# Every second load of weights moved from SyncE's queue to ScalarE's, in a two-block transformer kernel on one core

## Chip, cores and metric

One Trainium2 chip (trn2), one NeuronCore. The metric is the device time of one execution in microseconds (us); smaller is better.

## What is computed

Two blocks of two layers each, in fp32, on 256 tokens of width 1024. Every layer is a mixer and a feed-forward part, and almost all of its work is in products of the activations with large weight matrices. The first block, cut to its products:

```
for layer in range(DEPTH):                      # DEPTH = 2
    h = rmsnorm(x, attn_norm_g[layer])
    proj = h @ w_in[layer]                      # 1024 x 8208
    gm_u, gm_v, ssm_z, ssm_xbc, ssm_dt, da_q, da_k, da_v, gates = split_cols(proj, IN_SIZES)
    ...                                         # spatial gating, state-space scan, differential attention
    merged = (g[:, :, 0] * (y_a @ w_branch_a[layer]) + g[:, :, 1] * (y_b @ w_branch_b[layer])
              + g[:, :, 2] * (y_c @ w_branch_c[layer]))
    x = x + merged @ w_out[layer]
    h = rmsnorm(x, ffn_norm_g[layer])
    up = causal_dwconv(h @ ffn_w_up[layer], ffn_conv_w[layer], ffn_conv_b[layer])     # 1024 x 5632
    gate, val = jnp.split(up, 2, axis=-1)
    x = x + (jax.nn.silu(gate) * val) @ ffn_w_down[layer]                             # 2816 x 1024
```

The second block has the same shape with a pooling branch, a dilated attention, its own weights (w_in_2, w_up_2, w_down_2, ...) and a last norm.

## The kernel before

The weights go through the core in 312 groups, in one fixed order that all engines share. A group is at most 128 partitions x 2048 fp32 numbers (1 MB): eight k-tiles of 256 columns or four of 512. The list GROUPS holds them, and q is a group's number in it: XBC0 to XBC5 are q = 0 to 5, then QK0 to QK3 (6 to 9), V, Z, GV, GU, the gates GA, GB, GC, the branches BA, BB, BC, then OUT, UP0 to UP21 and DN0 to DN11, 78 groups a layer in each block.

Each group passes four stages:

- SyncE loads it into slot q % 5 of w_raw (`load`). It first waits until TensorE has finished group q-5, which used the slot: group_done starts at LOW = 5, so `wait_ge(group_done, q + 1)` says that groups 0 to q-5 are done. For the first groups all slots are free.
- ScalarE copies it, rounded, into slot q % 3 of w_hi (`high_part`, L424). It waits for the load and until TensorE has finished group q-3.
- VectorE subtracts and writes the rest into slot q % 5 of w_low, front half and back half (`low_part`, L412 and L416). Of three groups GpSimd makes the back half.
- TensorE makes three products for each pair (high x high, high x low, low x high) (`wide_products` L656 to L658, `proj_double` L717 and L728, `products` L644; for XBC2 to XBC5 of the first layer `high_first`, L828 to L833, which begins with the high part alone).

ScalarE and VectorE call `split_behind(b, i, n)` once a group: having done their share of group n's results, they make the parts of group n+3. The rest of their work (norms, convolution, scan, softmax, activations) stands in the same in-order streams, so a wait in one of them holds all that is behind it. In the first layer of block 1, ScalarE's stream around n = 0 and 1 is: high part of XBC3, four ACTIVATEs that open the convolution of XBC0 and XBC1 (L1234), high part of XBC4, the silu of XBC0 (L1296), and so on.

SyncE's stream holds all loads of weights in the order of q, and between them the small loads: the step weights (L485), the rows and tri behind group 6, amask, rope and the mixer's parameters behind group 7, and after DN5 of each layer the next gains (`next_gains`, L502), for which SyncE waits until the layer's own gains have been used.

Of the kernel before, what the change touches and what calls it, by code (L numbers as in the profile page):

```python
# [42 lines left out]
def build_program(nc, t_in, out):  # L43
# [17 lines left out]
    LOW, HIGH = 5, 3  # L61
# [80 lines left out]
    with ctx:  # L142
# [3 lines left out]
        def sem(name):  # L146
            return ctx.enter_context(nc.semaphore(name))


        raw = nc.alloc_sbuf_tensor_at("w_raw", [P, LOW, SLOT], f32, offset=-(-nc.sbuf_base // 32) * 32)  # L150
# [87 lines left out]
        w_loaded = [sem(f"w_loaded{n}") for n in range(LOW)]  # L238
        w_hi, w_lo_front, w_lo_back, group_done = sem("w_hi"), sem("w_lo_front"), sem("w_lo_back"), sem("group_done")
# [24 lines left out]
        GROUPS = [(b, i, n, g) for b in (1, 2) for i in range(LAYERS) for n, g in enumerate(PASS[b, i])]  # L264

        def at_group(b, i, n):

            return BASE[b] + i * NG[b] + n
# [4 lines left out]
        def splits(b, i, n):  # L273
            q = at_group(b, i, n) + HIGH
            return [q] if q < len(GROUPS) and q not in LATE else []
# [29 lines left out]
        def first_tile_count(q):  # L305

            return sum(o["form"] in "WD" and o["closes"] > 0 for _, _, _, o in GROUPS[:q + 1])

        def loaded_count(q):

            return 16 * sum(2 if GROUPS[p][3]["kind"] == "UP" and GROUPS[p][3]["n"] < 2 else 1 for p in range(q % LOW, q + 1, LOW))
# [11 lines left out]
        def group_view(t, slot, g):  # L323
            return t[:, slot, 0:g["kt"] * g["cols"]].rearrange("p (k n) -> p k n", k=g["kt"])


        def weight_source(b, i, g):
# [11 lines left out]
            def of(name, k0, k1, c0):  # L339
                return C[name][lay, k0:k1, c0:c0 + c].rearrange("a (k p) n -> p (a k) n", p=P)  # L340
# [13 lines left out]
                return C["w_pool_2"][lay, n, :, :].rearrange("a (k p) n -> p (a k) n", p=P)  # L354
            return of("w_in_2", 0, D, dict(PU=0, Q=1024, K=2560)[kind] + 256 * n)

        RESIDUES, CLASS = 4, S // 4

        def by_residue(tokens):
# [59 lines left out]
        def high_part(act, q):  # L419

            g = GROUPS[q][3]
            act.wait_ge(w_loaded[q % LOW], loaded_count(q))
            act.wait_ge(group_done, q - HIGH + 1 + LOW)
            act.activation(group_view(whi, q % HIGH, g), group_view(raw, q % LOW, g), ACT.Copy).then_inc(w_hi, 1)  # L424
# [38 lines left out]
        def _(sp):  # L463
            def load(b, i, n, source):
                q = at_group(b, i, n)
                sp.wait_ge(group_done, q + 1)
                sp.sem_inc(loads_cleared, 1)
                place = group_view(raw, q % LOW, GROUPS[q][3])
                if isinstance(source, list):
                    for h, part in enumerate(source):  # L470
                        sp.dma_start(place[:, :, 256 * h:256 * h + 256], part).then_inc(w_loaded[q % LOW], 16)
                else:
                    sp.dma_start(place, source).then_inc(w_loaded[q % LOW], 16)
# [54 lines left out]
            for i in range(LAYERS):  # L528
                for n, g in enumerate(PASS[1, i]):
                    if (i, n) not in ((0, 0), (0, 1), (0, 2)):  # L530
                        load(1, i, n, weight_source(1, i, g))
                    if i == 0:
                        if n == 4:
                            step_weights_in(0)
                        elif n == 6:
                            row_params(0)
                            sp.dma_start(tri[:, :], C["c_tri"]).then_inc(const_in, 16)
                        elif n == 7:
                            sp.dma_start(amask[:, :], C["c_amask"]).then_inc(const_in, 16)
                            sp.dma_start(rope[:, :, :, :].rearrange("p a b c -> p (a b c)"), C["c_rope"]).then_inc(const_in, 16)  # L540
                            mixer_params(0)
                        elif n == 8:
                            bias_store()
                    if i + 1 < LAYERS and g["name"] == "UP4":
                        scan_params(i + 1)
                    if i + 1 < LAYERS and g["name"] == "UP8":
                        mixer_params(i + 1)
                    if g["name"] == "DN5":
                        next_gains(1, i)
            sp.wait_ge(step("bias_stored"), 32)  # L550
            sp.sem_inc(loads_cleared, 1)
            for i in range(LAYERS):
                for n, g in enumerate(PASS[2, i]):
                    load(2, i, n, weight_source(2, i, g))
                    if g["name"] == "DN5":
                        next_gains(2, i)
                    if g["name"] in BIAS_AT:
                        bias_loads(sp, i, BIAS_AT[g["name"]])
# [564 lines left out]
        def _(act):  # L1123
            A = nc.scalar.activation

            def split_behind(b, i, n):
                for q in splits(b, i, n):
                    high_part(act, q)

            def split_late(b, i, name):  # L1130
                high_part(act, at_group(b, i, at_name[b][name]))
# [1308 lines left out]
```

## Time and profile before

| | |
|---|---|
| median of 3 runs | 1810.42 us (1809.36 to 1811.85) |
| the profiled execution | 1810.67 us |
| its span, first to last instruction | 1808.6 us |
| TensorE (PE) busy | 1798.4 us, 99% |
| VectorE (DVE) busy | 1390.0 us, 77% |
| ScalarE (ACT) busy | 1043.1 us, 58% |
| GpSimd (POOL) busy | 19.3 us, 1% |
| granted TensorE clock, mean | 0.998 |
| moved by DMA | 327.99 MB, mean 181 GB/s |
| packets' time in SyncE's queue (q1) | 61.2% of 16 DMA engines |
| packets' time in ScalarE's queue (q10) | 0.1% |

The busy share of an engine is of the whole span. It does not tell which engine waits for which: that stands in the views of waits and in the timelines. All times inside the execution count from the start of the span. Instructions that issue a DMA belong to an engine's sequencer (SPq, ACTq) and are not counted as busy.

### The profile page before, as it was taken

Reading aid. Unit: us, or ns where it says so; the run is one execution under the profiler, and the core shown is the slowest. Engines: PE = TensorE matmul, PEld = TensorE weight load, DVE = VectorE, ACT = ScalarE, POOL = GpSimd, SP = SyncE. Lnnn points to the kernel's source line nnn. Section 1 sums busy time; section 2 is a strip of 40 time slices with the busy share of each in tenths; the row PEclk is TensorE's granted clock in tenths of the full one; section 3 lists DMA queues with packets and bytes.
Section 4 is the critical chain, followed back from the end, with each engine's and each line's share of the span. In section 5 each row is a group of like instructions: output and inputs, shape, how many; then the busy total and the mean of one; then the engine's idle time right before and its main releaser. Section 6 shows DMA issues by size and latency. Waiting matters only on the chain.

```text
span 1808.6 us, 25852 instructions
## 1 busy us (share of the span) xinstructions
PE 1798.4 (99%) x10122; PEld 1565.9 (87%) x10122; DVE 1390.0 (77%) x2056; ACT 1043.1 (58%) x1291; POOL 19.3 (1%) x45
## 2 busy tenths in 40 slices
PE   9999999999999999999999999999999999999998
PEld 8888889888988888898888888898889888889887
DVE  7978887997697887799867756679957765578974
ACT  6657646775564874577644456555544456556543
POOL 2000000000000000000000000000000000000000
PEclk9999999999999999999999999999999999999999
DMA  9976555655988665555555565555556566555553
GB/s 227 205 164 156 174 184 189 202 193 184 181 164 167 159 176 181 168 187 187 198 180 192 178 191 184 181 169 191 191 179 196 178 196 187 175 180 184 192 181 105
DMA packets 254960, 327.99 MB, mean 181 GB/s; under 512 B 25908, under 2 KB 169536, under 8 KB 254840
## 3 DMA queue, kind: packets, MB, share of 16 engines
q1 hardware_dynamic: 254576, 326.00, 61.2%
q8 instruction: 80, 1.31, 0.3%
q14 instruction: 40, 0.33, 0.1%
q10 hardware_dynamic: 264, 0.35, 0.1%
HBM read 325.23 MB, written 1.09 MB: 180 GB/s over the span
## 4 chain that ended last, share of the span: by engine, by line
PE 97%; DVE 2%; DVEq 1%; issue 0%; ACT 0%; POOL 0%; ACTq 0%; POOLq 0%
PE psum L717 21%; PE psum L656 16%; PE psum L658 15%; PE psum L657 15%; PE psum L728 11%; PE psum L644 7%; PE psum L763 5%; DVEq L1591 1%; PE psum L865 1%; DVE xbc L1712 0%; PE psum L947 0%; PE psum L1099 0%; PE psum L1079 0%; PE psum L1086 0%; PE psum L667 0%; PE psum L1077 0%
## 5 line engine op out<-in xcount | busy, mean ns | idle before, releaser
L424 ACT ACTIVATE w_hi<-w_raw 128x2048 fp32r<-128x2048 f32 (+2 forms) x309 | 574.2, 1859 | 284.8 <-PE psum L658 247.0
L412 DVE TENSOR_TENSOR w_low<-w_raw,w_hi 128x1024 fp32r<-128x1024 f32 (+1 forms) x310 | 375.0, 1210 | 229.0 <-ACT w_hi L424 221.2
L656 PE MATMUL psum<-w_hi,act 128*128 128x512 f32 x1248 | 492.6, 395 | 0.2 <-DVE w_low L416 0.2
L658 PE MATMUL psum<-w_hi,act 128*128 128x512 f32 x1248 | 486.4, 390 | 0.0
L657 PE MATMUL psum<-w_low,act 128*128 128x512 f32 x1248 | 486.0, 389 | 0.0
L717 PE MATMUL psum<-act,w_hi 128*128 128x512 f32 x1664 | 391.5, 390 | 0.0
L717 PEld LDWEIGHTS psum<-act,w_hi 128*128 128x128 f32 x1664 | 307.9, 188 | 62.0 <-DVE xbc L2307 0.4
L416 DVE TENSOR_TENSOR w_low<-w_raw,w_hi 128x1024 fp32r<-128x1024 f32 (+2 forms) x307 | 360.7, 1175 | 0.0
L658 PEld LDWEIGHTS psum<-w_hi,act 128*128 128x128 f32 x1248 | 234.2, 188 | 49.6
L656 PEld LDWEIGHTS psum<-w_hi,act 128*128 128x128 f32 x1248 | 234.5, 188 | 48.4 <-ACT gates L1217 0.8
L657 PEld LDWEIGHTS psum<-w_low,act 128*128 128x128 f32 x1248 | 234.6, 188 | 46.2
L728 PEld LDWEIGHTS psum<-act,w_low 128*128 128x128 f32 x1664 | 208.7, 191 | 5.5
L728 PE MATMUL psum<-act,w_low 128*128 128x256 f32 x1664 | 210.6, 283 | 0.0
L644 PE MATMUL psum<-act,w_hi 128*128 128x256 f32 x704 | 128.8, 285 | 0.0
L644 PEld LDWEIGHTS psum<-act,w_hi 128*128 128x128 f32 x704 | 109.5, 191 | 1.0 <-issue 0.3
L1712 DVE SCALAR_TENSOR_TENSOR tmp<-tmp,cols 128x255 f32<-128x255 f32 x216 | 94.8, 480 | 11.9 <-issue 6.5
L644 PE MATMUL psum<-act,w_low 128*128 128x256 f32 x352 | 99.5, 283 | 0.0
L1188 ACT ACTIVATE act<-tmp 128x512 fp32r<-128x512 f32 x76 | 47.6, 627 | 75.6 <-DVE tmp L1620 34.3
L763 PE MATMUL psum<-act,w_hi 128*128 128x256 f32 x448 | 82.7, 286 | 0.3
L1428 ACT ACTIVATE tmp<-tmp 128x512 f32<-128x512 f32 x44 | 27.8, 632 | 92.4 <-DVEq L2101 69.9
L763 PEld LDWEIGHTS psum<-act,w_hi 128*128 128x128 f32 x448 | 69.9, 191 | 2.4 <-DVE act L1612 1.7
L644 PEld LDWEIGHTS psum<-act,w_low 128*128 128x128 f32 x352 | 67.4, 191 | 0.0
(286 smaller groups left out, 1583.3 us busy)
## 6 DMA issues: line engine op xcount, KB each, us to landing
w_raw<-in_w_in SPq DMA_DIRECT2D x121, 1024.0 KB, 6.1
w_raw<-in_ffn_w_up SPq DMA_DIRECT2D x40, 1024.0 KB, 5.1
w_raw<-in_w_up SPq DMA_DIRECT2D x40, 1024.0 KB, 5.1
w_raw<-in_ffn_w_down SPq DMA_DIRECT2D x16, 1024.0 KB, 5.6
w_raw<-in_w_down SPq DMA_DIRECT2D x16, 1024.0 KB, 5.1
w_raw<-in_w_branch_b SPq DMA_DIRECT2D x8, 1024.0 KB, 5.0
w_raw<-in_w_out SPq DMA_DIRECT2D x8, 1024.0 KB, 5.0
w_raw<-in_w_a SPq DMA_DIRECT2D x8, 1024.0 KB, 5.4
```

Of the source, the lines that this page charges most:

```text
L412: dve.tensor_tensor(lo[:, 0:cut, :], of[:, 0:cut, :], hi[:, 0:cut, :], ALU.subtract).then_inc(w_lo_front, 1)
L416: dve.tensor_tensor(lo[:, cut:, :], of[:, cut:, :], hi[:, cut:, :], ALU.subtract).then_inc(w_lo_back, 1)
L424: act.activation(group_view(whi, q % HIGH, g), group_view(raw, q % LOW, g), ACT.Copy).then_inc(w_hi, 1)
L644: last = mm(o, held, moved, start=start and k == ks[0] and m == 0, stop=stop and k == ks[-1] and m == 2, skip_group_check=shared)
L656: mm(o, xh, hi[:, k, :], start=g["opens"] and k == 0, stop=False)
L657: mm(o, xh, lo[:, k, :], start=False, stop=False)
L658: last = mm(o, xl, hi[:, k, :], start=False, stop=g["closes"] > 0 and k == g["kt"] - 1)
L717: last = mm(o, hi[:, k, f], both[:, g["tile"] + k, :, :], start=k == 0 and not low_first, stop=k == g["kt"] - 1 and low_first, skip_group_ ...
L728: last = mm(o[:, 1, :], lo[:, k, f], ahi[:, g["tile"] + k, :], start=k == 0 and low_first, stop=k == g["kt"] - 1 and not low_first, skip_g ...
L763: last = mm(o, held, moved, start=(half, t, k, m) == (0, 0, 0, 0), stop=half == 1 and k == 3 and m == 2, skip_group_check=True)
L1188: A(ahi[:, tiles, :], src, ACT.Copy).then_inc(step(done), 1)
L1712: last = STT(dst[t][:, o], src[:, s], col(b, wkey, tiles[t] * taps + tap), dst[t][:, o], ALU.mult, ALU.add)
```

## The change

`by_scalar(q)` is true for the odd groups from 5 on. SyncE's `load` returns at once for these, and ScalarE's `split_behind` loads them: having made the high part of group n+3, it calls `other_load(n + 5)` if n+5 is such a group. That waits for the same count of group_done as SyncE's load did and issues the same DMA to the same place with the same semaphore. Every slot has its loads in the same order as before, but by both queues in turn. SyncE's loads of even groups, its small loads and the first five groups stay where they were.

```
--- before.py
+++ after.py
@@ -354,6 +354,10 @@
                 return C["w_pool_2"][lay, n, :, :].rearrange("a (k p) n -> p (a k) n", p=P)
             return of("w_in_2", 0, D, dict(PU=0, Q=1024, K=2560)[kind] + 256 * n)
 
+        def by_scalar(q):
+
+            return LOW <= q < len(GROUPS) and q % 2 == 1
+
         RESIDUES, CLASS = 4, S // 4
 
         def by_residue(tokens):
@@ -463,6 +467,8 @@
         def _(sp):
             def load(b, i, n, source):
                 q = at_group(b, i, n)
+                if by_scalar(q):
+                    return
                 sp.wait_ge(group_done, q + 1)
                 sp.sem_inc(loads_cleared, 1)
                 place = group_view(raw, q % LOW, GROUPS[q][3])
@@ -1126,6 +1132,20 @@
             def split_behind(b, i, n):
                 for q in splits(b, i, n):
                     high_part(act, q)
+                freed = at_group(b, i, n) + LOW
+                if by_scalar(freed):
+                    other_load(freed)
+
+            def other_load(q):
+
+                b, i, n, g = GROUPS[q]
+                source, place = weight_source(b, i, g), group_view(raw, q % LOW, g)
+                act.wait_ge(group_done, q + 1)
+                if isinstance(source, list):
+                    for h, part in enumerate(source):
+                        act.dma_start(place[:, :, 256 * h:256 * h + 256], part).then_inc(w_loaded[q % LOW], 16)
+                else:
+                    act.dma_start(place, source).then_inc(w_loaded[q % LOW], 16)
 
             def split_late(b, i, name):
                 high_part(act, at_group(b, i, at_name[b][name]))
```

ScalarE at the program's start, rows 27 on, before: the high parts of XBC3 (waits w_loaded3) and XBC4 (w_loaded4), with the convolution's four ACTIVATEs between them.

```order
27 L424 ACTIVATE w_hi<-w_raw 128x2048 [waits group_done,w_loaded3,cols_in]
28 L1234 ACTIVATE xbc<-psum,cols 128x256 [waits banks_scaled]
29 L1234 ACTIVATE xbc<-psum,cols 128x256
30 L1234 ACTIVATE xbc<-psum,cols 128x256 [waits banks_scaled]
31 L1234 ACTIVATE xbc<-psum,cols 128x256
32 L424 ACTIVATE w_hi<-w_raw 128x2048 [waits group_done,w_loaded4]
33 L1296 ACT_TABLE_LOAD
```

The same rows of the changed kernel, whose lines have other numbers (L428 is L424 before, L1254 is L1234):

```order
27 L428 ACTIVATE w_hi<-w_raw 128x2048 [waits group_done,w_loaded3,cols_in]
28 L1148 DMA w_raw<-in_w_in 128x8x256 [waits group_done]
29 L1254 ACTIVATE xbc<-psum,cols 128x256 [waits banks_scaled]
30 L1254 ACTIVATE xbc<-psum,cols 128x256
31 L1254 ACTIVATE xbc<-psum,cols 128x256 [waits banks_scaled]
32 L1254 ACTIVATE xbc<-psum,cols 128x256
33 L428 ACTIVATE w_hi<-w_raw 128x2048 [waits group_done,w_loaded4]
34 L1316 ACT_TABLE_LOAD
```

The load of XBC5 (q = 5) has come in directly behind the high part of XBC3 and ahead of the four ACTIVATEs.

SyncE at the same place, before: row 12 is the loads of XBC3 and XBC4, row 13 the step weights, row 14 XBC5, row 15 QK0, row 18 QK1.

```order
12 L473 DMA w_raw<-in_w_in 128x8x256 [waits group_done] x2
13 L485 DMA gates<-in_w_in 128x8x16
14 L473 DMA w_raw<-in_w_in 128x8x256 [waits group_done]
15 L473 DMA w_raw<-in_w_in 128x4x512 [waits group_done]
16 L490 DMA rows<-in_rows 128x1314
17 L537 DMA tri<-in_c_tri 128x128
18 L473 DMA w_raw<-in_w_in 128x4x512 [waits group_done]
```

And in the changed kernel (L479 is L473 before):

```order
12 L479 DMA w_raw<-in_w_in 128x8x256 [waits group_done] x2
13 L491 DMA gates<-in_w_in 128x8x16
14 L479 DMA w_raw<-in_w_in 128x4x512 [waits group_done]
15 L496 DMA rows<-in_rows 128x1314
16 L543 DMA tri<-in_c_tri 128x128
17 L545 DMA amask<-in_c_amask 128x256
18 L546 DMA rope<-in_c_rope 128x32
```

The loads of XBC5 and QK1 are gone from it, so QK0, the rows, tri, amask and rope each stand one or two loads further ahead.

ScalarE within UP of block 1, first layer, before: a high part (w_loaded0), the silu of a gate, two copies of halves of the next group, the next high part (w_loaded1), the convolution's opening (L1234).

```order
193 L424 ACTIVATE w_hi<-w_raw 128x2048 [waits group_done,w_loaded0]
194 L1428 ACTIVATE tmp<-tmp 128x512 [waits up_conv]
195 L1228 ACTIVATE tmp<-psum 128x256 [waits first_tile]
196 L1228 ACTIVATE tmp<-psum 128x256 [waits group_done]
197 L424 ACTIVATE w_hi<-w_raw 128x2048 [waits group_done,w_loaded1]
198 L1234 ACTIVATE tmp<-tmp,cols 128x256 [waits up_whole,up_free]
199 L1234 ACTIVATE tmp<-tmp,cols 128x256
```

And in the changed kernel:

```order
218 L428 ACTIVATE w_hi<-w_raw 128x2048 [waits group_done,w_loaded0]
219 L1448 ACTIVATE tmp<-tmp 128x512 [waits up_conv]
220 L1248 ACTIVATE tmp<-psum 128x256 [waits first_tile]
221 L1248 ACTIVATE tmp<-psum 128x256 [waits group_done]
222 L428 ACTIVATE w_hi<-w_raw 128x2048 [waits group_done,w_loaded1]
223 L1148 DMA w_raw<-in_ffn_w_up 128x8x256 [waits group_done]
224 L1254 ACTIVATE tmp<-tmp,cols 128x256 [waits up_whole,up_free]
225 L1254 ACTIVATE tmp<-tmp,cols 128x256
```

A load stands behind the second of the two high parts, that of the odd group, and ahead of the convolution's opening; behind the first there is none.

## Rows read from the trace of the kernel before

**Rows 1.** The page, part 1: busy us of an engine (share) xinstructions.

```profile
PE 1798.4 (99%) x10122; PEld 1565.9 (87%) x10122; DVE 1390.0 (77%) x2056; ACT 1043.1 (58%) x1291; POOL 19.3 (1%) x45
```

**Rows 2.** Waits of PE, all five: us in total, times, longest.

```profile
PE psum L779 <- DVE act L1612: 1.8, 1, 1.8
PE psum L1043 <- POOL small L582: 1.3, 1, 1.3
PE psum L832 <- DVE act L1694: 0.5, 1, 0.5
PE psum L832 <- ACT w_hi L424: 0.2, 1, 0.2
PE psum L656 <- DVE w_low L416: 0.2, 1, 0.2
```

**Rows 3.** Waits of SyncE's sequencer, same columns, the longest row.

```profile
SPq L467 <- PE psum L658: 736.4, 151, 7.6
```

**Rows 4.** Timeline of ACT: start, us, instruction, [idle before <-what ended it].

```profile
27.02 1.90 ACT L424 ACTIVATE w_hi<-w_raw 128x2048 fp32r<-128x2048 f32 x1
30.40 1.93 ACT L1234 ACTIVATE xbc<-psum,cols 128x256 f32<-128x256 f32 x4 [1.48 <-DVE psum L1689]
35.84 1.92 ACT L424 ACTIVATE w_hi<-w_raw 128x2048 fp32r<-128x2048 f32 x1 [3.51 <-DMA w_raw<-in_w_in]
```

**Rows 5.** Source L473, one load at a time, groups 4 and 5: issue in ns.

```profile
L473 SPq DMA_DIRECT2D w_raw<-in_w_in x1: 5145/5145/5145, 15.0 to 15.0; - x1
...
DMA to landing us min/median/max: 20.8/20.8/20.8
...
L473 SPq DMA_DIRECT2D w_raw<-in_w_in x1: 3941/3941/3941, 23.5 to 23.5; - x1
...
DMA to landing us min/median/max: 16.7/16.7/16.7
```

**Rows 6.** Timeline of PE where XBC4 begins.

```profile
37.81 0.39 PE L832 MATMUL psum<-act,w_hi 128*128 128x256 f32 x1 [0.18 <-ACT w_hi L424]
```

**Rows 7.** Windows: busy us (x), PEclk, DMA share, GB/s.

```profile
26.00:28.00 2.00, 2.00 (x18) 2.00 (x18) 2.00 (x4) 2.00 (x3) 0.00 (x0) 1.00 1.02 77
...
37.00:46.00 9.00, 8.82 (x66) 7.57 (x64) 8.29 (x15) 8.97 (x11) 5.04 (x3) 1.00 1.04 322
```

**Rows 8.** Windows around the first wait, same columns.

```profile
8.00:11.00 3.00, 1.40 (x7) 0.31 (x4) 1.58 (x4) 2.45 (x5) 0.00 (x0) 0.96 1.02 231
11.00:14.00 3.00, 2.80 (x13) 2.83 (x14) 2.98 (x5) 1.85 (x5) 0.00 (x0) 0.50 1.07 233
14.00:17.00 3.00, 3.00 (x27) 3.00 (x27) 1.00 (x4) 1.36 (x5) 0.00 (x0) 0.97 0.96 226
```

**Rows 9.** Timeline of ACT in UP of block 1, layer 1.

```profile
803.01 1.92 ACT L424 ACTIVATE w_hi<-w_raw 128x2048 fp32r<-128x2048 f32 x1
805.82 1.09 ACT L1234 ACTIVATE tmp<-tmp,cols 128x256 f32<-128x256 f32 x2 [0.90 <-DVEq L2055]
```

**Rows 10.** Tile w_raw, 800 to 860 us: ns min/median/max, starts.

```profile
L473 SPq DMA_DIRECT2D w_raw<-in_ffn_w_up x9: 367/368/368, 801.8 to 846.3; - x9
...
DMA to landing us min/median/max: 4.9/5.0/5.2
```

**Rows 11.** Timelines of ACT, DVE and PE where DN6 and DN7 are made ready.

```profile
437.29 1.92 ACT L424 ACTIVATE w_hi<-w_raw 128x2048 fp32r<-128x2048 f32 x1 [4.76 <-DMA w_raw<-in_ffn_w_down]
439.98 1.92 ACT L424 ACTIVATE w_hi<-w_raw 128x2048 fp32r<-128x2048 f32 x1 [0.76 <-DMA w_raw<-in_ffn_w_down]
...
439.24 1.23 DVE L412 TENSOR_TENSOR w_low<-w_raw,w_hi 128x1024 fp32r<-128x1024 f32 x1 [4.49 <-ACT w_hi L424]
...
443.48 0.39 PE L656 MATMUL psum<-w_hi,act 128*128 128x512 f32 x1
```

**Rows 12.** Timelines of ACT and DVE where XBC4 of layer 1 is made ready.

```profile
492.06 1.92 ACT L424 ACTIVATE w_hi<-w_raw 128x2048 fp32r<-128x2048 f32 x1
...
499.37 1.23 DVE L412 TENSOR_TENSOR w_low<-w_raw,w_hi 128x1024 fp32r<-128x1024 f32 x1 [0.18 <-ACT w_hi L424]
```

## Prediction

> **What bounds the kernel now.** I read the page first, then what the engines waited for, then the queues, and at last the first 50 us in order of time. TensorE is busy 1798.4 us of 1808.6 [rows 1]. Its own waits come to 4.0 us in five pieces, and the two longest, 1.8 and 1.3 us, are for the split of x and a constant, not for weights [rows 2]. So no change of a load can win anything that can be measured: what is to be had is the last three waits, 0.9 us together. It can only lose, where something that TensorE needs comes later than it does now by more than its slack.
>
> A load starts when its slot is free. SyncE waited 736.4 us in 151 pieces for L658, one of five such lines, so it stands ready long before [rows 3]. In most of the program ScalarE stands ready too, for the same event: the high part of group q-2 waits for the same completed group q-5 that frees the slot of group q. Putting the load behind that ACTIVATE therefore moves it by little, provided ScalarE is not late. A 1 MB load in the feed-forward part lands 4.9 to 5.2 us after its issue, and from one issue to the next goes some 5.6 us (nine in 44.5 us) [rows 10]; the high part is wanted two groups after the issue, 11 us, so there is room for several us of delay.
>
> The exception is the start. There the DMA engines are full (share 1.02 to 1.04 [rows 7]), and the loads of w_in with 256 columns are slow. The loads of groups 4 and 5 (XBC4, XBC5) were issued at 15.0 and 23.5 us and landed 20.8 and 16.7 us later [rows 5]: at 35.8 and 40.2 us. ScalarE sat idle 3.51 us until group 4 landed, made its high part from 35.84 to 37.76 us [rows 4], and TensorE waited 0.18 us for it [rows 6]. Group 4 has no slack at all: each us that it lands later is a us of the program. Group 5 has some: TensorE comes to it only after the whole of XBC4.
>
> **The change, part by part.** 154 groups (5, 7, ... 311) leave SyncE's queue, with 158 DMAs, because the four UP1 have two each. Bytes, places and semaphores stay the same.
>
> 1. *Issue on ScalarE.* One issue costs 0.37 us on SyncE in the body [rows 10]; I take the same on ScalarE. The orders show that it always stands behind the high part of an odd group. In the tightest long loop, UP of block 1, that high part runs 803.01 to 804.93 us, and the next ACTIVATE starts at 805.82, after 0.89 us idle for VectorE [rows 9]. The 0.37 us fit in this, and would fit beneath the 1.92 us of the high part itself if the issue does not wait for its end. Cost 0. Were the cover gone, the loop would lose up to 0.37 us every second group, 11 pairs a layer, so 4.1 us a layer and 16 us in four, less the slack of each layer.
>
> 2. *Group 5 starts on a queue of its own.* This is the term that counts. Before, the queue was first in, first out: group 4 had the engines for itself until 35.8 us and group 5 came behind it, 4.3 us later [rows 5]. Now ScalarE meets the load of group 5 behind the high part of group 3, which runs 27.02 to 28.91 us [rows 4]; its slot was free before 23.5. So the issue falls between 27 and 29 us, with group 4 still 7 to 9 us from its landing. If each DMA engine takes from both queues in turn, all of group 5 is moved before group 4 is complete, and group 4 is late by the time that group 5 takes. Upper bound: the 4.3 us between their landings before, since both together end no later than 40.2 us. Lower bound: 1.05 MB at the highest rate of a stretch here, 322 GB/s [rows 7], 3.3 us. I take 3.8, the middle. TensorE stands still for that time at 37.8 us, because it has nothing else in its order.
>
> The Trainium skill, "DMA: Bandwidth & Descriptors", section "Queues, rings and completion order", says that each DMA engine goes round-robin between the queue rows with work. No run here yet shows two full queues; by this rule the sum keeps its 3.8 us, and by strict age of the transfers it would be 0.
>
> 3. *The clock.* Before, TensorE was busy only 1.40 us of 8 to 11 us, with 1.80 us idle in one piece, and its clock was then at half (0.50) from 11 to 14 us, with a small share of the stretch on each side (0.96 and 0.97) [rows 2, 8]. Counted together that is 0.24 + 3.0 + 0.18 = 3.4 us at 1.2 in place of 2.4 GHz. A stop of 3.8 us is longer than that one, so I expect the same stretch once more: it does half the work, a loss of 1.7 us. Bounds: 0, if it does not fall, and 1.7.
>
> 4. *What comes next at the start.* Group 5 lands at about the same time, and has room. Groups 6 to 15 are wanted 4 to 5 us later than before, because TensorE is, so their loads and VectorE's low parts gain slack. SyncE, rid of group 5, issues group 6, rows and tri sooner (its issues took 5.1 and 3.9 us here, against 0.37 in the body, since so much was outstanding [rows 5, 10]). Cost 0, and nothing is given back: TensorE has no idle time in which to catch up.
>
> 5. *The second place with two loads at once.* After DN5 of block 1, SyncE is held by next_gains, so DN6 and DN7 landed late: their high parts waited 4.76 and 0.76 us for the DMA and began at 437.29 and 439.98. The low front of DN6 ended at 440.47, and TensorE's first matmul of it started about 443.48 [rows 11], a slack of 3.0 us. Now DN7 comes over ScalarE at the same time as DN6. In turn, both are in by 439.98, so DN6 is late by at most 2.7 us. Cost 0, bound 0.3. In layer 1 the same.
>
> 6. *XBC of layer 1.* The same pair meets there, XBC5 now on its own queue beside XBC4. But there XBC4 is made high at 492.06 to 493.98 us without a wait for its load, and VectorE takes its low part only at 499.37 [rows 12]: 5.4 us of slack against the 4.3 of term 2. Cost 0; without that slack, 4.3.
>
> Sum: 3.8 + 1.7 = 5.5 us, on the profiled execution's 1810.67 (span 1808.6 and 2.1 around it), so 1816.2. The median of the runs lies 0.25 lower: 1815.9, and I say 1816.
>
> **The rivals.** A measurement here tells a change from none at about 0.2%, 3.6 us.
>
> *Group 4 is not delayed* (not slower). The DMA engines finish the older transfer first, or their time before 36 us is waiting for memory that a second queue fills: at 26 to 28 us they are busy 1.02 and yet move only 77 GB/s [rows 7]. That speaks for it: such time could be shared. Against it: the count of busy engine time is already full, one packet after another. Time 1810.4. It decides from the point where group 4 lands less than about 2 us late: then no fall of the clock, and the loss is below what can be told. Chance 0.30.
>
> *ScalarE's issue is held* while SyncE's is. SyncE's issues took 5.1 and 3.9 us here [rows 5]. If ScalarE's were stuck likewise until group 4 has landed at 35.8, group 4 would be on time, but the four ACTIVATEs of L1234 (1.93 us [rows 4]) would come first and its high part 1.9 us later. Time 1812.3, which counts as the same. Against it: ScalarE's own queue is empty. Chance 0.08.
>
> *The issue is not hidden* on ScalarE: with its wait it takes more than the 0.89 us. The two layers of block 1 have the tight loop; half of the 4.1 us a layer, the rest being taken by slack, makes 1814.5. Chance 0.04.
>
> *Faster*: the two queues shorten the slow stretch; at most the 0.9 us of the three last waits, 1809.5, and only chance makes that over 0.2%. Chance 0.03 with all that is unforeseen on that side.
>
> The forecast has the remaining 0.55. Its own range is 1813.7 (3.3 us and no fall of the clock) to 1818 (4.3 and 1.7, and up to 1.6 of a second half-clock stretch or of small late places).
>
> **How the numbers follow.** Slower by over 0.2%: nearly all of the forecast and the unhidden issue, 0.56. Within 0.2%: the first two rivals and a little of the forecast, 0.41. Faster 0.03. The range must reach to the rival at 1810.4, which has too much to be left out, and its lower edge lies just under it, at 1809.6; the upper one is 1818.
>
> **What the profile of after would show.** Right: ACTIVATE w_hi of group 4 starts at 38.5 to 40.5 us, not 35.8; a wait of TensorE at L832's place in XBC4 of 3 to 4.5 us; half clock soon behind it; from then on every group later by the same 5 to 6 us to the end, and no new waits after 70 us. ScalarE's queue carries about half the bytes. The issue of group 5 is seen near 27 us. Wrong: group 4 high at 36 us and TensorE's waits still 4 us together (first rival); an issue on ScalarE of over 4 us near 28 us (second); TensorE waiting for w_low within UP of block 1 (third).

## The result: 4.2 us slower

The changed kernel takes 1814.57 us in the median of 16 runs (1812.48 to 1815.62), the kernel before 1810.41 (16 runs, 1809.36 to 1811.85). The ratio is 1.0021, with a 95% interval of 1.0014 to 1.0027: 2.5 to 4.9 us slower. The execution in the profile took 1813.7 us with a span of 1811.6, so it is 0.9 us below its median.

The waits of TensorE after the change (columns as in [rows 2]; the line numbers behind the new functions are 4 to 20 higher, L838 is the old L832, L662 the old L656):

```profile
PE psum L838 <- ACT w_hi L428: 1.9, 2, 1.6
PE psum L785 <- ACT w_hi L1268: 1.9, 1, 1.9
PE psum L1049 <- POOL small L588: 1.3, 1, 1.3
PE psum L662 <- DVE w_low L416: 1.0, 1, 1.0
PE psum L662 <- DVE x L2087: 1.0, 2, 0.6
PE psum L838 <- DVE act L1714: 0.6, 1, 0.6
PE psum L785 <- DVE act L1632: 0.4, 1, 0.4
PE psum L662 <- DVE w_low L420: 0.2, 1, 0.2
```

They come to 8.3 us and not 4.0. Behind 30 us, five stops are new or longer, and each has a place. Four of them on the timeline of TensorE, the first matmul behind each stop, in order; the fifth, 0.42 us at 909.4 us, is the last one once more in the next layer:

```profile
37.81 0.39 PE L838 MATMUL psum<-act,w_hi 128*128 128x256 f32 x1 [1.57 <-ACT w_hi L428]
...
46.58 0.38 PE L838 MATMUL psum<-act,w_hi 128*128 128x256 f32 x1 [0.37 <-ACT w_hi L428]
...
59.11 0.50 PE L662 MATMUL psum<-w_hi,act 128*128 128x512 f32 x1 [1.05 <-DVE w_low L416]
...
448.42 0.50 PE L662 MATMUL psum<-w_hi,act 128*128 128x512 f32 x1 [0.56 <-DVE x L2087]
```

The first line needs care. Group 4 begins at 37.81 us in both executions [rows 6]. The stop in front of it is longer only because this execution came to it 1.4 us sooner: its first stop ended at 10.3 us and not at 11.2, and its clock stayed at full between 11 and 14 us, where it was at half before [rows 8], as the windows of TensorE show (busy us, count, granted clock, DMA share, GB/s):

```profile
8.00:11.00 3.00, 1.08 (x7) 1.00 1.01 234
11.00:14.00 3.00, 3.00 (x27) 1.00 1.03 227
14.00:17.00 3.00, 3.00 (x28) 1.00 1.00 197
```

The landing of group 4 resets that difference, and with it a stop of 0.4 us at 17.8 us that only this execution has. So from 37.8 us on the two traces can be laid over each other, group by group: the last matmul of group 4 comes at the same time in both, that of group 5 is 0.45 us later after the change, from group 7 on all are 1.5 us later, from DN6 of layer 0 of block 1 on 2.35, from DN6 of layer 1 on 3.0, and that stays to the end. Nothing is lost in block 2. The rest of this document is about these places.

**The start.** Timeline of ScalarE after the change:

```profile
26.48 0.40 ACTq L1148 DMA_DIRECT2D w_raw<-in_w_in  x1
...
35.85 1.91 ACT L428 ACTIVATE w_hi<-w_raw 128x2048 fp32r<-128x2048 f32 x1 [4.91 <-DMA w_raw<-in_w_in]
37.78 1.28 ACT L1316 ACT_TABLE_LOAD   x1
39.07 0.63 ACT L1316 ACTIVATE xbc<-xbc 128x512 f32<-128x512 f32 x1
39.61 1.00 ACT L1254 ACTIVATE xbc<-psum,cols 128x256 f32<-128x256 f32 x2
44.61 1.91 ACT L428 ACTIVATE w_hi<-w_raw 128x2048 fp32r<-128x2048 f32 x1 [4.00 <-DMA w_raw<-in_w_in]
44.62 0.39 ACTq L1148 DMA_DIRECT2D w_raw<-in_w_in  x1
```

The high part of group 4 starts at 35.85 us; it was 35.84 [rows 4]. The high part of group 5 starts at 44.61, with its landing; before, that landing was at 40.2 [rows 5]. ScalarE issued this load at 26.5 us and it took 18.1 us. The last line is the second half of the damage: the load of group 7 stands behind the high part of group 5, which waits for a landing, so it is issued at 44.62. Before, SyncE issued it at 37.6.

**DN6.** The same three engines as in [rows 11], after the change:

```profile
441.18 1.92 ACT L428 ACTIVATE w_hi<-w_raw 128x2048 fp32r<-128x2048 f32 x1 [7.08 <-DMA w_raw<-in_ffn_w_down]
443.01 1.90 ACT L428 ACTIVATE w_hi<-w_raw 128x2048 fp32r<-128x2048 f32 x1
...
443.13 1.23 DVE L416 TENSOR_TENSOR w_low<-w_raw,w_hi 128x1024 fp32r<-128x1024 f32 x1 [6.81 <-ACT w_hi L428]
444.28 1.22 DVE L420 TENSOR_TENSOR w_low<-w_raw,w_hi 128x1024 fp32r<-128x1024 f32 x1
445.41 1.22 DVE L416 TENSOR_TENSOR w_low<-w_raw,w_hi 128x1024 fp32r<-128x1024 f32 x1
446.55 1.22 DVE L420 TENSOR_TENSOR w_low<-w_raw,w_hi 128x1024 fp32r<-128x1024 f32 x1
447.68 1.51 DVE L2087 TENSOR_TENSOR x<-psum,x 128x512 f32<-128x512 f32 x2
```

DN6's high part starts at 441.18 in place of 437.29: 1.5 us of this are the start's, 2.4 are new. The first matmul of DN6 is not what suffers, its slack of 3.0 us covers that. What suffers is the operation queued behind the low parts on VectorE, the addition to x (L2087) that frees a PSUM bank. Now four low halves run back to back, and the addition comes at 447.68. Before it came at 444.20:

```profile
444.20 1.51 DVE L2067 TENSOR_TENSOR x<-psum,x 128x512 f32<-128x512 f32 x2
```

TensorE stops for it until 448.42.

### The profile page after: what moved, and what is told of

The parts are those of the page before. It is cut to its first block, busy times and chain, and to the rows that moved or that the text cites. A ratio compares the mean times of both kernels' runs of the same rounds, so it can differ in the third digit from the quotient of the medians.

```text
span 1811.6 us, 25698 instructions
## 1 busy us (share of the span) xinstructions
PE 1797.0 (99%) x10122; PEld 1564.0 (86%) x10122; DVE 1389.7 (77%) x2056; ACT 1043.3 (58%) x1291; POOL 20.7 (1%) x45
## 4 chain that ended last, share of the span: by engine, by line
PE 79%; DVE 12%; DVEq 4%; DMA 2%; issue 1%; SPq 1%; ACT 1%; ACTq 0%
PE psum L662 14%; PE psum L664 14%; PE psum L663 14%; PE psum L723 14%; PE psum L734 7%; PE psum L650 6%; PE psum L769 4%; DVE w_low L416 3%; DVEq L1611 3%; DVE w_low L420 3%; DVE tmp L1732 2%; DMA w_raw<-in_w_in 1%; DVE tmp L1742 1%; DMA w_raw<-in_ffn_w_down 1%; DVE tmp L2138 1%
## 5 line engine op out<-in xcount | busy, mean ns | idle before, releaser
L428 ACT ACTIVATE w_hi<-w_raw 128x2048 fp32r<-128x2048 f32 (+2 forms) x309 | 573.9, 1859 | 296.0 <-PE psum L664 239.4
L662 PE MATMUL psum<-w_hi,act 128*128 128x512 f32 x1248 | 493.1, 395 | 2.2 <-DVE w_low L416 1.0
L662 PEld LDWEIGHTS psum<-w_hi,act 128*128 128x128 f32 x1248 | 234.6, 188 | 51.1 <-DVE x L2087 1.8
L663 PEld LDWEIGHTS psum<-w_low,act 128*128 128x128 f32 x1248 | 234.7, 188 | 46.2
```

Source lines behind the costliest of these rows:

```text
L662: mm(o, xh, hi[:, k, :], start=g["opens"] and k == 0, stop=False)
L663: mm(o, xh, lo[:, k, :], start=False, stop=False)
```

## The experiments

All are compared with the kernel before, run on the same chip in the same rounds. The set of groups that ScalarE loads is one line (by_scalar), so most edits are that line; every edit is shown against the kernel after.

| run | ScalarE loads | median us (runs) | ratio, 95% interval |
|---|---|---|---|
| after | odd, 5 to 311 | 1814.57 (16) | 1.0021, 1.0014 to 1.0027 |
| body_only | odd from 17 | 1812.38 (11) | 1.0013, 1.0004 to 1.0022 |
| start_only | odd, 5 to 15 | 1812.90 (11) | 1.0014, 1.0005 to 1.0023 |
| dn7_only | 73, 151 | 1811.95 (11) | 1.0008, 0.9999 to 1.0017 |
| issue_first | odd, issued ahead of the high part | 1816.52 (6) | 1.0033, 1.0021 to 1.0045 |
| spared | odd from 17, not 73, 151 | 1810.25 (11) | 0.9998, 0.9989 to 1.0007 |
| gains_later | odd; DN6 ahead of next_gains | 1812.25 (11) | 1.0009, 1.0001 to 1.0018 |
| evens | even, 6 to 310 | 1816.56 (7) | 1.0030, 1.0020 to 1.0041 |
| all_scalar | all from 5 | 1811.40 (11) | 1.0005, 0.9996 to 1.0014 |
| group5_only | 5 | 1812.52 (11) | 1.0014, 1.0005 to 1.0022 |
| group7_only | 7 | 1810.42 (11) | 1.0000, 0.9991 to 1.0009 |
| group4_early | 4, issued at 11.5 us | 1812.97 (11) | 1.0015, 1.0006 to 1.0024 |
| body_issue_first | as spared, issued ahead | 1812.98 (11) | 1.0015, 1.0006 to 1.0024 |

The experiments ran in three sets: the first had body_only, start_only, dn7_only and issue_first, the second spared, gains_later, evens and all_scalar, the third the last four. The median of before was 1810.30, 1810.45 and 1810.30 us beside them. A single difference of less than about 1 us is therefore not to be leaned on without its trace.

### Where the loss is: the start, DN7, the rest

My theory after the result was the one above, three places. The rivals were a cost of each load on ScalarE, and the start alone.

**body_only**

```
-            return LOW <= q < len(GROUPS) and q % 2 == 1
+            return 3 * LOW + 2 <= q < len(GROUPS) and q % 2 == 1
```

> ScalarE loads only the odd groups from 17 on (148 of the 154), groups 5 to 15 stay on SyncE. My theory of the 4.2 us: three places, namely the start (groups 5 and 7 late), DN6 of layer 0 of block 1 (0.85 us in the trace of after) and DN6 of layer 1 (0.7 us). By it the start is as before, the two DN6 places stay: 1810.4 + 1.5 = 1811.9 us, and TensorE still waits at the first matmuls behind DN6 near 447 and 906 us. Rival, a cost of each load on ScalarE (issue or two queues at once, 4.2 us over 154 loads): 148 of 154 stay, 1814.4 us. Rival, the start alone: 1810.4.

**start_only**

```
+            return LOW <= q <= 3 * LOW and q % 2 == 1
```

> ScalarE loads only groups 5, 7, 9, 11, 13 and 15, everything later is SyncE's as before. Three places: the start's share of the 4.2 us, 4.2 - 1.5 = 2.6, so 1813.0 us; the waits at DN6 gone; w_raw of group 5 landed at about 44.5 us. A cost of each load: 6 of 154, 1810.6 us. The start alone: 1814.6.

**dn7_only**

```
+            return q in (73, 151)
```

> ScalarE loads only groups 73 and 151, the DN7 of the two layers of block 1. Three places: 1810.4 + 0.85 + 0.7 = 1811.9 us; DN6 lands 8.5 us after its issue in place of 6.2, and behind DN7. Rivals (a cost of each load, or the start alone): 1810.4, and DN6 lands as before.

**spared**

```
+            return 3 * LOW + 2 <= q < len(GROUPS) and q % 2 == 1 and q not in (73, 151)
```

> ScalarE loads the odd groups from 17 on except 73 and 151 (146 loads); the start and the two DN7 stay on SyncE. If the loss is in the start and the two DN6 places alone, nothing is left: 1810.4 us (1809.9 to 1810.9), and no wait of TensorE behind 70 us that before does not have. If each load on ScalarE, or two queues at once in the body, costs anything that the three places hide, 146 of 154 stay and the time is up to what is open between 1.5 (expected) and 2.1 us (measured) in the run from 17 on: 1811.

Measured: 1812.4 (1811.9 expected), 1812.9 (1813.0), 1811.95 (1811.9), 1810.25 (1810.4). The three places hold, the rivals fall: six loads at the start lose 2.6 us, two loads at DN7 lose 1.6, and the 146 others lose nothing. The interval of dn7_only just reaches 1 by itself; body_only less spared, which differ in the same two loads, gives 2.1 us. In the trace of dn7_only, its slowest execution, the two places cost 1.5 and 1.3 us, in that of body_only 0.75 each. The waits of TensorE in spared, all within the start but for the old 0.2 us:

```profile
PE psum L785 <- ACT w_hi L1268: 2.9, 1, 2.9
PE psum L1049 <- POOL small L588: 1.3, 1, 1.3
PE psum L838 <- DVE act L1714: 0.5, 1, 0.5
PE psum L838 <- ACT w_hi L428: 0.5, 1, 0.5
PE psum L662 <- DVE w_low L420: 0.2, 1, 0.2
```

In dn7_only DN6 lands 9.2 us after its issue, in after 8.5. The source view of DN6's load there:

```profile
L479 SPq DMA_DIRECT2D w_raw<-in_ffn_w_down x1: 372/372/372, 430.8 to 430.8; - x1
...
DMA to landing us min/median/max: 9.2/9.2/9.2
```

### Why DN6 is late

**gains_later**: as after, with one name changed in SyncE's list.

```
-                    if g["name"] == "DN5":
+                    if g["name"] == "DN6":
                         next_gains(1, i)
```

> As after, but SyncE takes the next layer's cols (next_gains of block 1) behind the load of DN6 and not ahead of it, so that DN6 is issued when its slot is free, near 425 us, and not at 432.6. DN7 stays on ScalarE. If DN6 is late because SyncE is held by next_gains while DN7 goes ahead on the other queue, the waits near 448 and 909 us go: 1814.6 - 1.5 = 1813.1 us. If two queues at once are enough to delay it, whatever the issue: 1814.6 us.

Measured 1812.25 us, 2.3 less than after (1.5 expected; a single difference can be off by that much). DN6 is issued at 426.4, lands 5.0 us later, and no longer meets DN7:

```profile
L479 SPq DMA_DIRECT2D w_raw<-in_ffn_w_down x1: 368/368/368, 426.4 to 426.4; - x1
...
DMA to landing us min/median/max: 5.0/5.0/5.0
```

The time of each group stands at +1.7 us from group 7 to the end of the program: DN6 costs nothing in either layer. So the two DN6 places are SyncE held by next_gains, while DN7, needed later, starts first on the other queue and DN6 then shares the engines with it.

### What the load of group 5 does, and group 7

**group5_only** and **group7_only**

```
+            return q == 5
```

> ScalarE loads group 5 (XBC5) alone. It should be issued near 26.4 us and land at 43.5 to 45 us (in before 23.45 and 40.16), so that TensorE stops 0.4 to 1.0 us at the first matmul of XBC5 near 46.6 us; group 7 is SyncE's again, issued near 38, and the stop near 59 us (1.05 us) goes or shrinks to what the sharing with group 5 still makes it late. Both of the start's stops together are 1.5 us in the trace of after. By my theory 1810.4 + 0.4 to 1.5: 1811.3 us. If the second stop hangs on the first alone, it stays in full: 1812 us or more.

```
+            return q == 7
```

> ScalarE loads group 7 (QK1) alone. It can't be issued before ScalarE has begun the high part of group 5, at 40.2 to 40.5 us (in before 37.6), so it lands 1 to 3 us later than 48.9, and its high part, which began at 48.90 with the landing in before, goes with it; its low part had 0.1 us of slack. So a stop of 0.5 to 2 us near 58 us: 1811.4 us. If the late landing of group 5 is what makes the stop near 59 us in after, and not group 7's own queue, nothing is lost here: 1810.4 us.

Measured 1812.5 and 1810.4 us. Here I was wrong twice. Group 7 on its own costs nothing: issued at 39.4 us, it lands at 49.7, 0.8 us later than in before, and that is still in time. Its stop in after (1.05 us) needs both loads on ScalarE: there its issue stood behind the late high part of group 5 (44.6 us) and it landed at 51.3. With group 5 alone on ScalarE, SyncE issues group 7 at 34.6, it lands at 48.5, and this stop is gone. And group 5 by itself costs 2.2 us, more than I gave it. In its trace it lands at 46.2 us, and the stop has a second cost. Windows of TensorE in group5_only:

```profile
44.00:47.00 3.00, 1.70 (x14) 1.00 1.06 344
47.00:50.00 3.00, 1.84 (x8) 0.61 1.02 251
50.00:53.00 3.00, 3.00 (x23) 0.82 1.02 150
```

The stop is 2.46 us (it ends at 48.16), and the clock falls to its lower level for a part of the next windows: TensorE finishes group 5 3.8 us later against before than it finished group 4, 2.5 by the stop and 1.3 by the clock.

**all_scalar**

```
+            return LOW <= q < len(GROUPS)
```

> ScalarE loads every group from 5 on (307 loads), SyncE none: twice the issues on ScalarE, and one queue for the weights again. A cost of each issue on ScalarE would double: 1810.4 + 2 x 4.2 = 1818.8 us. If only the places cost, the DN6 ones are gone (DN6 and DN7 on one queue, in order, not held by next_gains) and the start is late at groups 5, 6, 7 and 8, each behind a high part: 1812 to 1815.5 us, middle 1813.5.

Measured 1811.4 us, under what I expected. Twice the issues on ScalarE, and a smaller loss: that excludes a cost per issue once more. Group 5 is again issued at 26.2 us, but lands at 43.5. Group 6 is now behind it on the same queue, while SyncE's small loads come even earlier, among them the rows (657 KB), issued at 23.4 us. Its group is done 0.26 us late, group 7's 0.45. DN6 is issued at 428.2, lands at 433.4, costs nothing.

**evens**

```
+            return LOW <= q < len(GROUPS) and q % 2 == 0
```

> ScalarE loads the even groups (6, 8, ... 310) in place of the odd ones. DN6 (72, 150) is then ScalarE's and isn't held by next_gains: it should be issued near 428 us, land by 434, and cost nothing. The start: group 5 is SyncE's again and lands near 40 us; group 6 waits behind the high part of group 4, so it is issued at 35.9 us and not 27.5, and group 8 behind that of group 6, at 44 to 47 in place of 41.7. Their slack is 1.5 us or less, so the start still costs 1 to 4 us. Sum: 1811.5 to 1814.5 us, middle 1813. A cost of each load: 1814.6 as after.

Measured 1816.56 us, outside my 1811.5 to 1814.5; the DN6 part held (issued at 434.4, landed 5.0 us later, no stop), the start did not. The load of group 8 was issued by ScalarE at 45.7 us and that of group 9 by SyncE at 45.1. Both sources:

```profile
L479 SPq DMA_DIRECT2D w_raw<-in_w_in x1: 409/409/409, 45.1 to 45.1; - x1
...
DMA to landing us min/median/max: 14.8/14.8/14.8
```

```profile
L1148 ACTq DMA_DIRECT2D w_raw<-in_w_in x1: 391/391/391, 45.7 to 45.7; - x1
...
DMA to landing us min/median/max: 15.4/15.4/15.4
```

They land within 1.2 us of each other, at 59.8 and 61.1. In before group 8 was issued at 41.7 and landed at 54.8, group 9 only at 46.8. So group 8, which TensorE wants first, is 6.3 us late: 4.0 by its issue behind a high part, and 2.3 since it took 15.4 us, with group 9 issued 0.6 us ahead of it on the other queue, and not 13.0, with group 9 behind it on its own. ScalarE waits 5.99 us for it with its other work behind, and TensorE stops once for 5.2 us, for xbc, which ScalarE makes behind that high part.

### Two queues at once: does the older load suffer?

This is the prediction's own mechanism, so it was put to the groups ahead of it.

**group4_early**

```
+            return q == 4
...
             first_high(0)
+            other_load(4)
```

> Only group 4 (XBC4) is ScalarE's, issued behind the first high part, near 12 us in place of 15.0 and on a queue of its own beside SyncE's loads of groups 2 and 3; all else is as before. This puts the prediction's mechanism to the groups ahead: if a second queue takes turns with SyncE's at the engines' full rate (14 to 24 us), groups 2 and 3 land up to 4.3 us late and group 4 early. Group 3 has 5 us of slack, group 2 has 1.2, so up to 3 us would be lost there, 1813.5 us, or won back in part since group 4 lands sooner. If age or a separate limit of each queue decides, groups 2 and 3 land as before (22.6 and 26.2 us) and group 4 sooner than 35.8: 1809 to 1810.4 us, the win being the wait for group 4, 0.2 to 1.8 us. I expect 1810.5.

Measured 1812.97 us, where I had expected 1810.5 and had given 1813.5 to the mechanism. The back half of group 2, SyncE's, issued at 9.9 us, lands 18.2 us later, at 28.0 (before 22.6), group 3 at 32.1 (before 26.2), group 4 at 29.0. TensorE stops 2.53 us for group 2:

```profile
28.05 1.06 ACT L1274 ACTIVATE w_hi<-w_raw 128x1024 fp32r<-128x1024 f32 x1 [3.28 <-DMA w_raw<-in_w_in]
...
29.15 0.39 PE L838 MATMUL psum<-act,w_hi 128*128 128x256 f32 x1 [2.53 <-ACT w_hi L1274]
```

The DMA view of 20 to 24 us in group4_early (queue: packets, MB, share of 16 engines) shows the taking in turns in a pure form. q1 is SyncE's queue, q10 ScalarE's:

```profile
q10 hardware_dynamic: 436, 0.45, 74.1%
q1 hardware_dynamic: 431, 0.42, 31.6%
```

436 packets against 431. So the older load does suffer here. The turns are equal in packets and not in time: ScalarE's took 74.1% of the engines' time, SyncE's 31.6%, and both together moved 221 GB/s where the kernel before moved 325 in the same 4 us. In after the older load did not suffer; the same view of 26 to 36 us shows that there was room. The kernel before, and then after:

```profile
DMA packets 2303, 1.35 MB, mean 135 GB/s; under 512 B 1061, under 2 KB 2302, under 8 KB 2302
...
q1 hardware_dynamic: 2302, 1.34, 96.9%
```

```profile
DMA packets 2274, 1.70 MB, mean 170 GB/s; under 512 B 945, under 2 KB 2028, under 8 KB 2273
...
q1 hardware_dynamic: 1775, 1.18, 83.2%
q10 hardware_dynamic: 498, 0.51, 15.1%
```

ScalarE's queue moved 0.51 MB of group 5 in these 10 us, and SyncE's lost only 0.16 of its 1.34 MB (245 of its packets, those of 2 KB and more, are now group 6's, in the place of group 5's); the rate rose from 135 to 170 GB/s. Group 4 was in that stretch, and landed on time (35.83 us). The engines counted as busy 97% of the time before, yet had room. Group 5 was the one that lost, 4.4 us. Its company was not only the rest of group 4 but group 6, which SyncE issued at 23.9 us, ahead of it, and which landed sooner than in before (41.5 in place of 43.3), and behind group 6 the rows (657 KB), issued at 27.7 and not 35.8 us, with tri, amask and rope. From 36 to 44 us after:

```profile
q1 hardware_dynamic: 1526, 2.09, 74.0%
q10 hardware_dynamic: 542, 0.54, 19.8%
```

The run issue_first (below) divides the 4.4 us: there group 5 is issued at 23.8 us beside group 6 and lands at 42.6, so some 2.4 us are the company, and the other 2.0 the later issue. In all_scalar, without group 6 ahead but with the small loads, it lands at 43.5. So the company is not group 6 alone; how much is the small loads', no run divides, and the split is good to about 1 us.

Between 26 and 36 us the two queues had 498 and 1775 packets, not equal numbers. Some 945 of the 1775 are under 512 B, nearly all of them the step weights', but without them it is still 498 against 830. Nor do they make the stretch slow: from 26 to 28 us the kernel before has none of them.

```profile
q1 hardware_dynamic: 150, 0.15, 101.9%
```

These 150 packets of 1 KB filled 16 engines for 2 us, which works out at 0.22 us a packet. From 20 to 24 us it is 0.05 (1302 packets, 106.4%), and for ScalarE's packets of 1 KB between 26 and 36 us after 0.05 as well (498 packets, 15.1%). So the packets of one queue were slow while those of the other, on the same engines, were not. In group4_early, where group 4 is on ScalarE's queue, it is ScalarE's packets that are slow (0.11 us against 0.05 for SyncE's, by the shares above). That fits slow packets which belong to group 4, on whichever queue, and would be why the older load lost nothing in after and did in group4_early; no run tests it, and what holds ScalarE's queue back from an equal share is open too.

### The place of the issue

**issue_first** and **body_issue_first** (the latter with the groups of spared)

```
             def split_behind(b, i, n):
-                for q in splits(b, i, n):
-                    high_part(act, q)
                 freed = at_group(b, i, n) + LOW
                 if by_scalar(freed):
                     other_load(freed)
+                for q in splits(b, i, n):
+                    high_part(act, q)
```

> As after, all 154 loads on ScalarE, but each is issued ahead of the high part and not behind it. ScalarE then waits only for the freed slot and not for the landing of the group two before, so groups 5 and 7 should be issued near 23 and 38 us, as in before, and land near 40 and 49. If the late issue is what costs at the start, that loss is gone and DN6 stays: 1811.9 us. If it is two queues at once that delay the start (contention, not the time of issue), nothing is won: 1814.6. If at once group 4 is delayed by a group 5 that is issued while it moves (the mechanism that the prediction had): above 1814.6, and the high part of group 4 later than 35.9 us.

> As the run spared (groups 5 to 15 and the two DN7 on SyncE, 146 loads on ScalarE, 1810.25 us), but each load is issued ahead of the high part, as in issue_first. There the trace showed some nine places behind 150 us at which the time grew by 0.1 to 0.45 us, 3.2 us together, where ScalarE is on the path and the issue (0.37 us) now stands before its work. If that is the price of an issue without cover: 1810.25 + 3.2 = 1813.5 us. If those places came of the late DN6 and the start: 1810.3 us.

Measured 1816.5 and 1813.0 us. The first lies where I had put a delay of group 4, but that delay is not there, and in its trace the start is repaired: group 5 is issued at 23.8 us and lands at 42.6, group 7 is issued at 35.7, and neither makes TensorE stop. Group 4 lands at 35.7, on time, though group 5 was beside it for 12 us. But in the body the time grows. body_issue_first has 2.7 us over spared (3.2 expected) for the same loads in another order. The waits of TensorE in body_issue_first that spared does not have:

```profile
PE psum L662 <- ACT gates L1237: 0.8, 2, 0.4
...
PE psum L894 <- DVE rstd L1616: 0.5, 3, 0.2
```

At GA2, once a layer of block 1, it is ScalarE's next operation that comes late by about one issue (0.4 us). The times of the groups grow as well at UP0 of every layer (0.4) and near a layer's first groups (up to 0.4, part of which comes back); that it is the same there is likely, not shown. So 0.37 us per issue is a real price where it stands uncovered, and behind the high part it is covered.

Of issue_first 6.2 us are lost in the median: 2.7 as in body_issue_first, up to 1.6 for the DN6 places, and 1.9 or more that I can't place. The trace of it is its fastest execution (1814.22 of 1814.2 to 1817.5 us) and shows no stop for groups 5 and 7 at the start; of the DN6 places only the second costs anything in it (0.8 us). That the other executions stop at the start is likely, but no trace shows it.

## Why the prediction came out right, and where it did not

The time, the sign and the range held. The mechanism did in part: the start is the main place and two queues at once a cause there, but it is another group that comes late, and over a third of the loss (1.6 of 4.2 us) is elsewhere. That the sum came near the measured time is luck: its two terms, 3.8 and 1.7 us, measured 0 in the trace of after, and the 4.2 us come from terms that were put at 0.

**Term 2, group 4 late by 3.8 us: this step failed.** "If each DMA engine takes from both queues in turn, all of group 5 is moved before group 4 is complete ..." Group 4 landed at 35.83 us as before. The engines did take from both queues, but there was capacity for both: the share of busy engines [rows 7] was read as full, and the low GB/s beside it, which the prediction noted for its first rival, was the truer sign. The reading under it, "group 4 had the engines for itself until 35.8 us", was wrong as well. Group 5 is 1024 packets of 1 KB (256 columns), group 6 has packets of 2 KB, and between 35.8 and 40.2 us the kernel before moved only 494 packets under 2 KB. So over half of group 5 was in when group 4 landed, on one queue already, and the second queue had little to add. The first rival's condition came true, its time (1810.4) did not, because neither it nor the forecast asked what else was late.

**Term 4, "Group 5 lands at about the same time, and has room": this failed too, and it was the loss.** Group 5 landed 4.4 us late. Two things were missed. Its issue moves from 23.45 to 26.5 us, because ScalarE reaches it only when group 3 has landed. And SyncE, rid of group 5, issues group 6 at once: the load that is needed later is ahead of the one that is needed sooner (about 2.0 and 2.4 us of the 4.4, the second with the small loads behind group 6). The term gave this as a gain. Group 7, whose issue now stands behind a high part that itself waits for group 5, was not priced. Alone the start costs 2.6 us (start_only), 2.2 with group 5 alone (group5_only), a difference that the measurement can't resolve; in the traces of after and start_only, where group 5 comes less late than in group5_only's, group 7's stop is 1.1 of the 1.5 and 2.0 us.

**Term 3, the clock, 1.7 us: not in the trace of after, and real elsewhere.** After stops of 1.9, 1.6, 0.4 and 1.05 us it stayed at full. After 2.46 us in group5_only it fell, and so it did in group4_early after 2.53 us (0.61 from 29 to 32 us) and in evens after 5.2 us; in group5_only that cost 1.3 us, less than the term. One stretch of half clock in one execution was too thin a base: at the first wait (1.8 us in before, 1.9 in after) it fell in one and not in the other.

**Term 5, DN6, was mis-sized:** 0 with a bound of 0.3; measured 1.6 us for the two layers (dn7_only), 0.85 and 0.7 in the trace. The lateness was estimated well, 2.4 us of at most 2.7, and so was the slack of the first matmul. What was left out is what stands behind the waiting low parts on VectorE: the addition to x, on which a PSUM bank hangs, with less slack than the matmul that was looked at.

**Term 1, the issue, 0:** right. spared and all_scalar show it; body_issue_first shows the price without cover, 0.37 us at each place where ScalarE is on the path, together 2.7 us. The rival "the issue is not hidden" falls, and the rival that ScalarE's issue is held falls as well: it took 0.40 us at 26.5 while SyncE's took 3.8 and 6.3 (at 23.9 and 27.7 us).

**Term 6, XBC of layer 1, 0:** right. Its load is issued late there too, at 490.4 us behind the high part, and lands at 502.9 in place of 496.0, and TensorE does not stop.

The Trainium skill, "DMA: Bandwidth & Descriptors", section "Queues, rings and completion order", has each DMA engine go round-robin between the queue rows with work. group4_early agrees from 20 to 24 us (436 against 431 packets). The trace of after does not show equal turns, neither from 26 to 36 us (498 against 1775) nor from 36 to 44 (542 against 1526), and the sum of 3.8 us that I hung beside this rule did not come true.

## What to carry to other kernels

Here one queue kept the weights' loads in the order in which they are needed; two did not (group 6 landed ahead of group 5, DN7 ahead of DN6). Before a load moves to another engine, ask for each place with several loads in flight what its old neighbours do when it is gone: the next load moves up, and if it is needed later than the one moved, it now takes its bandwidth. Ask as well what the new engine waits for ahead of the issue. An issue behind an operation that waits for a landing is late just when landings are late, as that of group 7 was, so the lateness feeds itself.

When a producer comes late, the slack of its consumer is not the answer. Go down the queue of the engine that waits with it, and take the least slack of all that stands behind.

Splitting the loads won nothing anywhere: in the runs where it cost nothing (spared), TensorE was the bound already [rows 1, 2].

## What I had not expected of the hardware

A busy share of the DMA engines of 0.97 is not a full load: with a second queue the same 10 us moved 1.70 in place of 1.35 MB. A packet of 1 KB stood for 0.22 us of engine time in one stretch and for 0.05 in another, and the share was near 1 in both, so it can't tell work from waiting.

TensorE's clock did not follow equal stops equally. The first stop at the start, 1.8 us long, was followed by half clock from 11 to 14 us in before, start_only and all_scalar (0.50), and by full clock in body_only, dn7_only, gains_later and four others (1.00); behind first stops of 2.9 and 2.5 us, in spared and group7_only, it fell (0.54). With the end of that stop, at 10.3 to 11.2 us, this puts up to 2 us between two profiles of the start, and here the landing of group 4 then took the difference back.

The landing of group 5 came at 43.5, 44.6, 44.8, 45.0 and 46.2 us in the five traces in which ScalarE issued it at 25.9 to 26.5 us, and at 38.6 to 40.8 us in the eight in which SyncE did. These are traces of different kernels, so they don't show that it scatters more on ScalarE's queue. The executions of after, start_only and group5_only spread over 3.1 to 3.5 us and those of spared, body_only and group7_only over 1.0 to 1.3, which fits a start that hangs on this landing; but those of before spread over 2.5 us too, and it was not tested.
